# A hybrid RG-LRU and gMLP decoder layer on eight cores: new orders on three engines, a scan into its own input, constant products ahead of the real ones, and x on a second DMA queue

### What does this kernel compute?

```python
hm = rms_norm(x, g_mix) * (1.0 + sc_m) + sh_m        # sc_m, sh_m, gt_m, sc_f, sh_f, gt_f: silu(c) @ w_ada + b_ada
xr, yg, u, v = split(hm @ w_in)                      # 512 columns each
xc = causal_conv(xr, state, conv_w, conv_b)          # 4 taps
r, i = sigmoid(block_diag(xc, w_ra, b_ra)), sigmoid(block_diag(xc, w_ri, b_ri))
a = exp(8 * r * log_sigmoid(lru_l))
h = scan(h * a + sqrt(1 - a * a) * i * xc)           # over the sequence; reset at its first token
rg_out = h * gelu(yg)
sg_out = u * (w_s @ layer_norm(v) + b_s)             # per head, chunks of 128
x = x + gt_m * (concat(rms_norm(rg_out), rms_norm(sg_out)) @ w_out)
hf = rms_norm(x, g_ffn) * (1.0 + sc_f) + sh_f
x = x + gt_f * (square(relu(hf @ w_ff1)) @ w_ff2)
y = rms_norm(x, g_final)
```

### Which lines change?

VectorE, ScalarE and TensorE take their instructions in new orders. Four things are more than order. The scan writes over its own input, so that `rr` is no longer its output. TensorE multiplies a constant tile with itself (`warm`) 25 times ahead of and between the first products. The eight loads of `x` are issued from ScalarE. The wait for the two gates is split in two, with a looser condition for each. The second pair of `u` comes after the token mixing, and `PLACES` gives some pieces other slots.

```diff
             load_scales(0)
-            load_x(0)
+            load_scales(1)
...
-                g.tensor_copy(RG[:, j, 0:CHUNK], rr[:, b, SEQ - CHUNK:SEQ])
+                g.tensor_copy(RG[:, j, 0:CHUNK], xc[j][:, SEQ - CHUNK:SEQ])
...
+            def warm(n):
+
+                for _ in range(n):
+                    mm(bank_at(5)[:, 0:P], mean_x[:], mean_x[:], start=True, stop=True)
+
             def inputs(j, *ks):
                 for k in ks:
                     conv_input(j, k)
 
             pe.wait_ge(S["consts_set"], 8)
+            warm(10)
             pe.wait_ge(S["silu_ready"], 1)
+            warm(4)
             scale_strips(0)
+            warm(3)
             scale_turn(0)
+            warm(5)
             scale_strips(1)
+            warm(3)
+            scale_turn(1)
...
-            inputs(1, 5)
+            inputs(0, 6)
             sum_x(2)
-            inputs(0, 6, 7)
             vector_half("sh_m", 0)
+            inputs(0, 7)
             vector_half("sh_m", 1)
             inputs(1, 6, 7)
             shift_strips()
             inputs(2, 0)
             shift_turn()
-            inputs(2, 1, 2)
-            vector_half("gt_m", 0)
+            inputs(2, 1, 2, 3)
             pe.wait_ge(S["gates_in"], 16)
             pe.wait_ge(S["consts_set"], 13)
-            inputs(2, 3)
             gate_product("gr", 0, 0)
+            vector_half("gt_m", 0)
+            gate_product("gi", 1, 0)
+            inputs(2, 4)
             vector_half("gt_m", 1)
-            gate_product("gi", 1, 0)
-            inputs(2, 4, 5)
             gate_product("gr", 0, 1)
-            inputs(2, 6)
+            inputs(2, 5)
             gate_product("gi", 1, 1)
-            inputs(2, 7)
+            inputs(2, 6, 7)
             vector_half("sc_f", 0)
...
-            vector_half("sh_f", 1)
             project_pair("yg", 0)
             project_pair("yg", 1)
+            vector_half("sh_f", 1)
             project_pair("u", 0)
-            project_pair("u", 1)
             mix_tokens("mixs", 1, TB)
             mix_tokens("mix", 0, CHUNK)
+            project_pair("u", 1)
             sum_own("ss_sg", sq_own, JB, mean_h, {0: (S["sg_sq"], 1)})
...
+            def load_x(k):
+                act.dma_start(xin[:, k, :], x_d[k]).then_inc(x_in[k], 16)
+
             act.dma_start(par[:], par_d).then_inc(S["par_in"], 16)
+            load_x(0)
...
+            for k in range(1, KD):
+                load_x(k)
...
-            scale_x(0)
-            scale_x(1)
-            square_x(0)
-            square_x(1)
-            for q in (1, 2):
-                square_x(2 * q)
+            for q in range(3):
                 scale_x(2 * q)
                 scale_x(2 * q + 1)
+                square_x(2 * q)
                 square_x(2 * q + 1)
             square_x(6)
+            scale_x(6)
             square_x(7)
-            scale_x(6)
             scale_x(7)
...
-            def gate_values(j):
+            def gate_r(j):
                 b = j % 2
                 if j >= 2:
-                    act.wait_ge(S["h_kept"], j - 1)
-                for name, dst, bias in (("gr", rr, half_ra), ("gi", ig, half_ri)):
-                    when_full(act, f"{name}{j}")
-                    s.activation(groups(dst[:, b, 0:3 * GG], GG), three(f"{name}{j}", GG), ACT.Tanh,
-                                 bias=bias[:, j:j + 1], scale=0.5).then_inc(S["gate_act"], 1)
-                    act.wait_ge(S["gate_act"], 2 * j + 1 + (name == "gi"))
-                    act.sem_inc(free_of(f"{name}{j}"), 1)
+                    act.wait_ge(S["q_done"], j - 1)
+                when_full(act, f"gr{j}")
+                s.activation(groups(rr[:, b, 0:3 * GG], GG), three(f"gr{j}", GG), ACT.Tanh, bias=half_ra[:, j:j + 1],
+                             scale=0.5).then_inc(S["r_done"], 1)
+                act.wait_ge(S["r_done"], j + 1)
+                act.sem_inc(free_of(f"gr{j}"), 1)
+
+            def gate_i(j):
+                b = j % 2
+                if j >= 2:
+                    act.wait_ge(S["term_done"], j - 1)
+                when_full(act, f"gi{j}")
+                s.activation(groups(ig[:, b, 0:3 * GG], GG), three(f"gi{j}", GG), ACT.Tanh, bias=half_ri[:, j:j + 1],
+                             scale=0.5).then_inc(S["i_done"], 1)
+                act.wait_ge(S["i_done"], j + 1)
+                act.sem_inc(free_of(f"gi{j}"), 1)
 
             def decays(j):
 
                 b = j % 2
                 act.wait_ge(S["lam_step"], LAM_STEPS)
+                if j >= 2:
+                    act.wait_ge(S["scan_done"], j - 1)
                 s.activation(aa[:, b, 0:SCAN_W], rr[:, b, 0:SCAN_W], ACT.Exp, scale=decay[:, j:j + 1],
                              bias=decay[:, j:j + 1]).then_inc(S["decay_done"], 1)
                 act.wait_ge(S["decay_done"], j + 1)
                 s.activation(rr[:, b, 0:SCAN_W], rr[:, b, 0:SCAN_W], ACT.Tanh, scale=decay_n[:, j:j + 1],
                              bias=decay_n[:, j:j + 1]).then_inc(S["act_chain"], 1)
+
+            def square_a(j):
+                b = j % 2
                 act.wait_ge(S["ix_done"], j + 1)
...
             first_tap(1)
-            gate_values(0)
+            gate_r(0)
+            gate_i(0)
             decays(0)
+            gate_r(1)
+            square_a(0)
+            gate_i(1)
+            table_of(ACT.Sqrt)
             roots(0)
+            first_tap(2)
             table_of(ACT.Tanh)
-            gate_values(1)
             decays(1)
-            first_tap(2)
+            square_a(1)
+            table_of(ACT.Sqrt)
             roots(1)
             table_of(ACT.Tanh)
-            gate_values(2)
+            gate_r(2)
+            gate_i(2)
             decays(2)
             first_tap(3)
+            square_a(2)
+            with_shift(vT, vT, T_V, ACT.Identity, S["v_scaled"], S["v_done"])
+            gate_r(3)
+            table_of(ACT.Sqrt)
             roots(2)
             table_of(ACT.Tanh)
-            with_shift(vT, vT, T_V, ACT.Identity, S["v_scaled"], S["v_done"])
-            gate_values(3)
+            gate_i(3)
             decays(3)
+            square_a(3)
+            table_of(ACT.Sqrt)
             act.wait_ge(S["v_done"], 2 * JB)
             act.dma_start(v_d, vT[:]).then_inc(S["v_stored"], 16)
...
-            roots(3)
             act.wait_ge(S["v_stat"], 4)
             for i, r in enumerate((P, TB)):
                 s.activation(v_std[0:r, i:i + 1], mv[0:r, i, 1:2], ACT.Sqrt, bias=eps[0:r, :]).then_inc(S["v_std_done"], 1)
+            roots(3)
             table_of(ACT.Gelu_apprx_tanh)
...
+            act.wait_ge(S["h_kept"], JB)
+            act.wait_ge(S["rg_done"], 1)
+            s.activation(sq_own[:, JB:KD, :], RG[:], ACT.Square).then_inc(S["rg_sq"], 1)
             act.wait_ge(S["sg_done"], 2 * JB)
             s.activation(sq_own[:, 0:JB, :], SG[:], ACT.Square).then_inc(S["sg_sq"], 1)
             root("ss_sg", N_SG)
...
-            gain_in(0)
-            sample_gain(0)
-            gain_in(1)
-            sample_gain(1)
-            for d in (15, 13, 11, 9, 7, 5, 3):
...
-            assert steps[0] == LAM_STEPS
-            for q in range(1, 4):
-                gain_in(q + 1)
-                sample_gain(q + 1)
-                add_square(2 * q)
-                add_square(2 * q + 1)
-            for i in range(3):
+            gain_in(3)
+            sample_gain(3)
+            add_square(2)
+            add_square(3)
+            gain_in(4)
+            sample_gain(4)
+            for k in range(4, KD):
+                add_square(k)
...
-                v.tensor_tensor_scan(rr[:, b, 0:SCAN_W], aa[:, b, 0:SCAN_W], xc[j][:, 0:SCAN_W], 0.0, ALU.mult, ALU.add
+                v.tensor_tensor_scan(xc[j][:, 0:SCAN_W], aa[:, b, 0:SCAN_W], xc[j][:, 0:SCAN_W], 0.0, ALU.mult, ALU.add
...
+            root_x(0)
+            root_x(1)
             turn("sh_m")
             v.tensor_copy(sh[:], turned[:]).then_inc(S["ada_ready"], 1)
...
             v.tensor_copy(hm[:, :, TOK:TOK + 2], sh[:, :, 0:2]).then_inc(S["sh_ready"], 1)
+            root_x(2)
+            dve.wait_ge(S["x_rstd"], 3)
+            v.tensor_copy(rs[:, N_X, :], rstd_x[:, OWN0:TOK]).then_inc(S["own_rstd"], 1)
+            row_in(0)
             row_in(1)
+            for d in (15, 13, 11, 9, 7, 5, 3):
+                step(v.scalar_tensor_tensor(ser, ser, 1.0 / d, s2, ALU.add, ALU.mult))
+            step(v.scalar_tensor_tensor(ser, ser, 1.0, s1, ALU.add, ALU.mult))
...
+            gate_input(0)
             turn("gt_m")
             biased(ada[:, GATED["gt_m"], :, :], "gt_m").then_inc(S["ada_ready"], 1)
-            gate_input(0)
             scan_input(0)
-            scan(0)
+            gate_input(1)
             row_in(2)
             row_fix(2)
-            gate_input(1)
+            scan(0)
             taps(2)
             scan_input(1)
             scan(1)
...
```

(111 more changed lines are left out.)

### Where does the old version spend its time?

How to read it: one execution, slowest core, us unless ns; L and a number is a source line. 1 busy time by engine, 2 the same in 40 slices (tenths; PEclk the granted TensorE clock), 3 DMA queues, 4 the chain that set the end, 5 groups by cost and what they waited for, 6 DMA issues and landing times.

```text
span 322.5 us, 5697 instructions; the slowest of 8 cores (318.8 to 322.5 us)
## 1 busy us (share of the span) xinstructions
PE 284.9 (88%) x2166; PEld 237.6 (74%) x2166; DVE 127.5 (40%) x301; ACT 82.5 (26%) x119; POOL 10.4 (3%) x43
## 2 busy tenths in 40 slices
PE   1489899999598796999659799999999999999992
PEld 0356565555355466779559799999999989899991
DVE  3044458285524739438840444111111111211146
ACT  2145652024844474479010130000000000000001
POOL 2000000011002001000000000000000000000000
PEclk9997999999969799899958999999999999999997
DMA  7999999999946007079999999987787885850001
GB/s 166 304 327 320 353 316 329 319 334 352 331 185 260 2 0 262 0 270 318 325 313 334 338 348 337 350 302 268 265 290 269 295 278 198 291 205 3 0 2 69
DMA packets 12747, 79.25 MB, mean 246 GB/s; under 512 B 1440, under 2 KB 3632, under 8 KB 6704
## 3 DMA queue, kind: packets, MB, share of 16 engines
q1 hardware_dynamic: 12400, 78.51, 72.1%
q10 hardware_dynamic: 288, 0.35, 0.3%
q0 software_dynamic: 32, 0.02, 0.0%
HBM read 78.02 MB, written 0.85 MB: 245 GB/s over the span
## 4 chain that ended last, share of the span: by engine, by line
PE 73%; DVE 9%; issue 6%; ACT 5%; DMA 4%; SPq 1%; DVEq 1%; ACTq 0%
PE psum L627 19%; PE psum L643 18%; PE psum L429 12%; PE psum L604 6%; PE psum L476 5%; PE psum L448 5%; PE psum L487 4%; DMA xin<-x 4%; DVE xc L958 2%; PE psum L516 2%; DVE rs L1019 1%; ACT L669 1%; DVE row L928 1%; DVE ig L994 1%; SPq L305 1%
## 5 line engine op out<-in xcount | busy, mean ns | idle before, releaser
L429 PE MATMUL psum<-hm,w_xr_sb 128*128 128x344 f32 x192 | 66.5, 496 | 0.2 <-issue 0.2
L627 PE MATMUL psum<-hf,ring 128*128 128x138 f32 x512 | 63.2, 280 | 0.0
L627 PEld LDWEIGHTS psum<-hf,ring 128*128 128x128 f32 x512 | 61.5, 189 | 0.8 <-issue 0.8
L643 PE MATMUL psum<-hidden,ring 128*128 128x136 f32 x512 | 61.8, 279 | 0.0
L643 PEld LDWEIGHTS psum<-hidden,ring 128*128 128x128 f32 x512 | 60.4, 190 | 0.1
L429 PEld LDWEIGHTS psum<-hm,w_xr_sb 128*128 128x128 f32 x192 | 39.0, 209 | 23.1 <-issue 8.9
L1157 DVE TENSOR_TENSOR pre<-psum,rs 128x272 f32<-128x272 f32 x16 | 7.1, 442 | 81.9 <-PE psum L627 81.7
L814 ACT ACTIVATE sq_own<-x 128x408 f32<-128x408 f32 (+1 forms) x3 | 1.5, 506 | 120.0 <-DVE x L1033 120.0
L487 PE MATMUL psum<-hm,ring 128*128 128x138 f32 x192 | 25.1, 294 | 2.8 <-DVEq L966 2.8
L487 PEld LDWEIGHTS psum<-hm,ring 128*128 128x128 f32 x192 | 24.5, 200 | 3.9 <-issue 3.8
L476 PE MATMUL psum<-xc,gates_sb 128*128 128x346 f32 x48 | 18.2, 521 | 6.2 <-ACTq L732 3.6
(11 more groups left out here) (134 smaller groups left out, 207.6 us busy)
## 6 DMA issues: line engine op xcount, KB each, us to landing
ring<-pieces SPq DMA_DIRECT2D x32, 1024.0 KB, 10.0
ring<-pieces SPq DMA_DIRECT2D x15, 2048.0 KB, 18.8
xin<-x SPq DMA_DIRECT2D x8, 516.0 KB, 15.5
ring<-scales SPq DMA_DIRECT2D x8, 512.0 KB, 12.6
w_xr_sb<-w_xr SPq DMA_DIRECT2D x8, 256.0 KB, 18.9
x<-x SPq DMA_DIRECT2D x1, 544.0 KB, 19.7
y<-y_out SPq DMA_DIRECT2D x2, 272.0 KB, 2.1
gates_sb<-gates SPq DMA_DIRECT2D x1, 512.0 KB, 19.3
```

Source lines behind the costliest of these rows:

```text
L429: last = mm(bank[:, i, :], w_xr[:, k, P * j:P * j + P], hm[:, k, XG * i:XG * i + XG], start=k == 0, stop=k == KD - 1)
L627: last = mm(bank_at(6 + b % 2)[:, EXT * c:EXT * c + EXT], w[:, k, P * c:P * c + P], hf[:, k, :], start=k == 0 and (b > 0 or c == 0), stop= ...
L643: last = mm(out_tile(o), w[:, c, P * o:P * o + P], hidden[:, b % 2, c, :], start=b == 0 and c == 0 and o % 3 == 0, stop=final and c == 1, ...
```

### How fast was the old version?

| what | value |
| --- | --- |
| times of three runs | 322.94, 345.00, 346.48 us (median 345.00) |
| profiled execution, its own time | 324.01 us |
| span of its slowest core, and of all cores | 322.5 us, 318.8 to 322.5 us |
| TensorE busy | 284.9 us (88%) |
| VectorE busy | 127.5 us (40%) |
| ScalarE busy | 82.5 us (26%) |
| GpSimd busy | 10.4 us (3%) |
| DMA | 79.25 MB, mean 246 GB/s |
| granted clock of TensorE, by core | 0.952 to 0.958 |
| share of the chain of waits that is TensorE | 73% |

### What was expected?

TensorE was taken to bound the kernel where the change acts, with 73% of the chain of waits. Start 3.5, recurrent pauses 5, clock 2 and u 2 sum to 12.5 us off 324.0: 311.5 us, range 303 to 320 us.

### Did it help?

Run time went up by 12.1%.

| what | before | after |
| --- | --- | --- |
| all times of the first comparison | 322.94, 324.81, 345.00, 346.48 us | 362.64, 362.69, 362.88, 363.28 us |
| median | 334.9 us | 362.8 us |
| span of the slowest core in the profile | 322.5 us | 361.7 us |
| spans of the cores | 318.8 to 322.5 us | four at 332.6 to 336.3, four at 360.5 to 361.7 us |
| TensorE busy | 284.9 us | 316.8 us |

The change made the kernel slower, by a ratio of 1.121 (95% interval 1.106 to 1.135), where 311.5 us had been predicted.

A forecast was written before the change was run, and what follows sets the result against it.

The forecast's parts named there:

- The feed-forward stage behind is untouched.: Feed-forward stage, behind the changed part: the prediction took it as unaffected and counted only TensorE's pauses and slow products ahead.
- The second strip should come some 4 us sooner … 3.5 us in all for the start.: Start, TensorE's 10.5 us wait for scales: x leaves their queue, so the second strip comes sooner; 3.5 us with constant products.
- Constant products in the pauses should save most of that 1.8 us.: Start: six products take 3.81 us at first, 2.01 us later; constant products should save most of the 1.8 us difference.
- The split gates, the freed buffer and the earlier taps should remove most of them, say 5 us: Recurrent stage: most of TensorE's 3.6 and 2.8 us pauses, from ScalarE's and VectorE's order of gates and taps, go: 5 us.
- 2 us of clock: Recurrent stage: the clock stood at 0.80 of full in one busy stretch; fewer pauses should give back 2 us.
- The second pair of u now fills part of it: 2 us.: Ahead of the output product: about 2 us of u products fill part of TensorE's 4.4 us wait for squares, saving 2 us.
- The strongest way to the other side: Start and new orders: x issues delay ScalarE, constant products delay the first strip, waits trade places: 325 us; slower: chance 0.05.

### Why was the prediction wrong?

The prediction was 12.5 us less than 324.0; the kernel takes 362.8 us. The main cause of the measured outcome is a lower clock that the new order brings on: in every one of eight executions of the whole change two to six cores had a lower mean clock; in the two that were profiled, TensorE of such a core was granted 0.81 of its clock from about 174 us through the feed-forward stage. Those cores ended at 358 to 362 us where their neighbours at full clock ended at 332 to 338 us. This is two thirds of the loss; the other third, 12 to 15 us on every core, is a late start (x on a second queue, some 7 us) and a worse mixing stage. With x on its old queue, the turn of `sh_f` early and the second pair of u ahead of the mixing, and all else of the change kept, the kernel took 326.9 us, 1.009 of the kernel before on the same chip, and no core was lowered.

Point by point:

- **"The feed-forward stage behind is untouched."** This step failed, and it was the dearest. The code there is the same, but on the profiled core its two products took 74.3 and 71.7 us instead of 63.2 and 61.8. Here is how the level set in on that core, in stretches of 2 us (PE, PEld, DVE, ACT, POOL busy, then clock, DMA share, GB/s):

```profile
174.00:176.00 2.00, 0.37 (x4) 0.16 (x2) 1.26 (x6) 0.00 (x0) 0.00 (x0) 0.94 1.05 328
176.00:178.00 2.00, 0.97 (x7) 1.00 (x8) 0.48 (x4) 0.66 (x1) 0.00 (x0) 0.81 0.98 322
178.00:180.00 2.00, 0.41 (x3) 0.18 (x2) 1.00 (x1) 0.38 (x1) 0.00 (x0) 0.59 1.05 342
186.00:188.00 2.00, 2.00 (x17) 2.00 (x16) 0.00 (x0) 0.00 (x0) 0.00 (x0) 0.81 1.03 344
200.00:202.00 2.00, 2.00 (x16) 2.00 (x16) 1.23 (x6) 1.46 (x6) 0.00 (x0) 0.81 1.02 356
```

  The level fell from 1.00 to 0.81 while this core's own TensorE stood idle, between the end of u at 174.4 us and the sum of the squares at 177.0. From idle at 0.50 (1.2 GHz) a core at full clock comes back to 1.00 (2.4 GHz), this one only to 0.81, which is neither level, and stays there through 120 us of unbroken work. The Trainium skill, in "TensorE: Matmul & The Clock Gate", Part 1, tells of such a third level: a limiter of peak current that takes all cores of a die to 13/16 of the clock once three of them run dense products. The level agrees with the trace's 0.81. That it takes the whole die doesn't: of the cores 0 to 3 two were at 1.00 and two at 0.81, and the kernel before had all eight at 1.00 from 200 to 300 us in its profile.

- **What brings the level.** On one chip the whole change had it in 4 of 4 executions (16 of 32 cores), the kernel before in 2 of 7 (4 of 56 cores), and the kernel with three parts undone in none of 4. On another chip the whole change with x alone on its old queue had 32 of 48 cores lowered, and with the turn alone early 22 of 32; with the turn early and the second pair of u ahead of the mixing 12 of 48 were, as in the kernel before there (10 of 56), though still in 5 of 6 executions. The late second pair of u is what stands out: behind it TensorE goes from 7.5 us of pause into products at half clock, pauses for 2.7 us and again for 2.2 us. It is not shown to be enough: u was not put back by itself, and on a third chip cores 4 to 7 never took the level in 21 executions of three kernels with the late u. Why that pattern trips it, and why whole pairs of cores take it and others not, stays open. The constant products are not enough to trip it: the kernel without a lowered core has them.

- **"The second strip should come some 4 us sooner … 3.5 us in all for the start."** This step failed. The 6.3 us of waiting that it named in one piece stand ahead of the first strip, whose scales were first of the large loads in the queue already; only the 4.2 us ahead of the second were open. By medians of the eight cores the second strip ran at 12.3 us instead of 12.4, and the third at 22.9 instead of 19.1. Through SyncE's queue x and the scales had come in the order in which they are used; from a second queue x took bandwidth that the scales needed, and the loads together moved no more than before (316 GB/s from 10 to 20 us, against 320). The loads of x hardly came sooner, those of the scales much later (core 0, before and then after; the last number is the median time from issue to landing, in us):

```profile
xin<-x SPq DMA_DIRECT2D x8, 516.0 KB, 15.2
ring<-scales SPq DMA_DIRECT2D x8, 512.0 KB, 13.4
```

```profile
xin<-x ACTq DMA_DIRECT2D x8, 516.0 KB, 14.6
ring<-scales SPq DMA_DIRECT2D x8, 512.0 KB, 19.7
```

  The first sum of x stood at 48.8 us instead of 43.5, of which 1.9 us are six products that the new order puts ahead of it. "DMA: Bandwidth & Descriptors" of the Trainium skill, section "Issuing engines are not separate DMA queues", says that loads of all issuing engines run on the same 16 DMA engines and interleave. By that rule the trace agrees: nothing was gained, only the order was lost. With x back on the old queue and all else kept the first sum stood at 42.1 us, and cores at full clock ended some 7 us sooner (medians of 328.4 and 327.2 us on two chips, against 335.0 and 335.3). That start is 1.4 us ahead of the old one with 1.9 us more work done, 3.3 us in all: about what was forecast, but without the move of x that was to bring it. The start put into the old kernel alone cost it 3.4 us (324.5 against 321.1 us on the same chip). The prediction had seen that both share one memory, and priced it at nothing.

- **"Constant products in the pauses should save most of that 1.8 us."** This came true only with x on its old queue. There the first six products took 1.97 us on 23 of 24 cores (three kernels), and the next six 2.0, where they had taken 2.9 to 3.8 and 2.0 to 2.6 us. With x on ScalarE's queue TensorE waits for `w_xr` behind the constant products, and then for the third strip, and the products come slow again: the first six took 1.97 to 3.59 us and the next six 2.65 to 3.81. Without the constant products the first sum of x came at 48.9 us, with them at 48.8. Before (core 0), with x back (core 4), and after (core 0):

```profile
14.03 3.44 PE L429 MATMUL psum<-hm,w_xr_sb 128*128 128x344 f32 x6
```

```profile
14.50 1.97 PE L429 MATMUL psum<-hm,w_xr_sb 128*128 128x344 f32 x6
```

```profile
15.19 3.59 PE L422 MATMUL psum<-hm,w_xr_sb 128*128 128x344 f32 x6 [1.60 <-DMA w_xr_sb<-w_xr]
21.97 1.76 PE L400 MATMUL psum<-ring,silu 128*32 128x128 f32 x32 [3.20 <-DMA ring<-scales]
23.66 2.96 PE L422 MATMUL psum<-hm,w_xr_sb 128*128 128x344 f32 x6
```

- **"The split gates, the freed buffer and the earlier taps should remove most of them, say 5 us", and 2 us of clock.** This failed. From the first sum of x to the transposes of v a core at full clock took 94.2 us instead of 93.2 (47.59 to 141.78, and 43.49 to 136.73), though 1.9 us of products had moved out of this stretch to ahead of the sum. The wait for ScalarE's gates did fall from 3.6 to 1.4 us. But VectorE now does twelve small steps of `lam`, 3.1 us, between the rows and the taps, where there were none before. The first gate waits 4.7 us for taps that start at 70.8 instead of 65.5 us; TensorE's own products for them came 3.3 us later, and VectorE, still at those steps, took them up 2.0 us later still. A product of `gt_m`, 1.9 us, that stood ahead of this gate now stands behind it, so that TensorE is there sooner to wait. And the wait for the turn ahead of the second v grew from 2.8 to 5.2 us. The pauses changed places, and the clock fell with them: the six gate products behind the new pause took 3.80 us, as those behind the old one had, against 2.0 us at full clock.

- **"The second pair of u now fills part of it: 2 us."** This failed and turned round, and its size was wrong from the start: the pair is 3.9 us of products at full clock, not about 2. On an undisturbed core the products stand so:

```profile
163.66 2.93 PE L499 MATMUL psum<-wsT,v_tok 8*64 8x8 f32 x32 [7.50 <-DVEq L991]
166.52 5.22 PE L480 MATMUL psum<-hm,ring 128*128 128x138 f32 x32
174.40 1.16 PE L509 MATMUL psum<-sq_own,mean_h 128*128 128x136 f32 x8 [2.66 <-ACT sq_own L832]
177.75 10.04 PE L608 MATMUL psum<-merged,ring 128*128 128x136 f32 x64 [2.19 <-DVE merged L1050]
```

  The mixing had started at 154.9 us before. Now its bank 6 is held by `sh_f`, whose turn VectorE takes only behind its last scan, and TensorE stands for 7.5 us at the place that u used to fill with 3.9 us. It comes back at half clock, so that u takes 5.2 us instead of 3.9, and behind it the squares are still waited for 2.7 us. From the transposes of v to the output product it is 36.0 us instead of 28.6. With the turn alone early the wait fell to 3.2 to 4.0 us, and cores at full clock ended about 3 us sooner (medians of 332.3 and 332.2 us on two chips); with u put back as well it was some 1 us more (331.0), because VectorE's work ahead of the squares then shows as a wait of 7.8 us.

The strongest way to the other side was named as waits that trade places, at 325 us. Half of that came true, with a higher price: at full clock this kernel takes 332 to 337 us. That a stage whose code is untouched could slow down wasn't thought of, though two of the three times shown before, 345.0 and 346.5 us, lay 22 us above the third, and asked for it.

### What carries over to other kernels?

A load on another engine's queue comes no faster when the memory is already full; it only gives up the order in which one queue delivers, so put the loads in the order of their first use. Before a small, late turn or copy is moved on the engine that is not the bottleneck, look up which PSUM bank it frees and who wants it next. When times of one kernel fall into groups some 7% apart, read the granted clock of every core before anything else: it can fall in a stage that nobody touched, and compare kernels by cores at the same clock.

### What did the runs show of the hardware?

- Besides 0.50 and 1.00 there is a granted clock of 0.81 that can last from 174 us to the end. In 120 us of it 885 products were done, at 1.00 it was 1,056. Where it lasted, it took whole pairs of cores (0 and 1, 2 and 3, 4 and 5, 6 and 7) at once, while other pairs of the same four stayed at 1.00.
- It depends on the chip. On one chip the kernel before had lowered cores in 7 of 7 executions, always among the cores 0 to 3, at a cost of some 10 us and not 25. There the clock went up and down; core 0 of the kernel with the turn undone:

```profile
200.00:205.00 5.00, 5.00 (x38) 5.00 (x37) 0.27 (x1) 0.37 (x1) 0.00 (x0) 0.81 1.01 344
215.00:220.00 5.00, 5.00 (x45) 5.00 (x44) 1.39 (x4) 0.00 (x0) 0.00 (x0) 1.00 0.95 310
225.00:230.00 5.00, 5.00 (x38) 5.00 (x38) 0.97 (x4) 0.00 (x0) 0.00 (x0) 0.81 0.91 265
```

- It seems to depend on the order of the work ahead: the same 32 products of u, moved ahead of the token mixing, took the lowered cores on one chip from 22 of 32 (four executions) to 12 of 48 (six executions).
- Two queues did not share evenly: ScalarE's eight loads of x, 4.1 MB, left to SyncE's queue so little that a load of scales for the third strip, issued at 3.9 us, landed 17.8 us later:

```profile
3.94 17.79 DMA ring<-scales
```
